# Moving the down weight casts, inverse roots on ScalarE, and residuals added by DMA in an eight-core encoder block

## The diff under test

Five things change.

- The sixteen casts `wdS <- w_down` move from units 4 to 34 of up (every second unit) to units 33 to 108 (every fifth), so into the third part.
- The inverse roots of all norms: instead of Sqrt on ScalarE and a reciprocal on VectorE, ScalarE computes the logarithm and then the exponential of -0.5 times it.
- The residuals `x` and `r1`: instead of a load into a small tile (`xc`, `xd`) and an addition on GpSimd, a DMA on GpSimd's queue adds the HBM data to the SBUF tile (`accum_op=ALU.add`), with at most four under way; the `r1` of the last group is added by such DMAs for chunks 0, 2, 4, 6, 8, 10, by GpSimd for 1, 3, 5, 7, 9, 11, and by VectorE for 12 to 15 (before: VectorE for every third chunk, GpSimd for the rest).
- The space of `xd` serves as two more result rows, so the rows rotate through 10 pairs and not 9.
- The loads of the last group's `r1` go to other places, and wait less.

```diff
+    rows.append([at("row18", [128, TW], F32, RA + 16512), at("row19", [128, TW], F32, RA + 19264 + 7584 + 2752)])
...
-            e.activation(out=rs0[t % 2][:], in_=bank(7)[:, 0:TN], func=AF.Sqrt,
+            e.activation(out=rs0[t % 2][:], in_=bank(7)[:, 0:TN], func=AF.Ln,
                          bias=cvec[:, C_EPS:C_EPS + 1]).then_inc(act_done, T.mark(act_done, ("root", t)))
+            p.wait_ge(act_done, ("root", t))
+            e.activation(out=rs0[t % 2][:], in_=rs0[t % 2][:], func=AF.Exp, scale=-0.5).then_inc(
+                act_done, T.mark(act_done, ("rs", t)))
...
                 if name == "squares 2":
-                    square_of(mix[:, c, :], key, c, name, [(pool_done, ("r1", key[1], c))])
+                    square_of(mix[:, c, :], key, c, name, [(add_x[c % 4], (key[1], c))])
...
-                             func=AF.Sqrt, bias=cvec[:, C_EPS:C_EPS + 1]).then_inc(
+                             func=AF.Ln, bias=cvec[:, C_EPS:C_EPS + 1]).then_inc(
                     act_done, T.mark(act_done, ("root", name, g, t)))
+            r = rstdD if name == "ff norm" else rstd
+            p.wait_ge(act_done, ("root", name, g, 1))
+            e.activation(out=r[:], in_=r[:], func=AF.Exp, scale=-0.5).then_inc(
+                act_done, T.mark(act_done, ("rstd", name, g)))
...
-            e.reciprocal(out=rs0[t % 2][:], in_=rs0[t % 2][:]).then_inc(dve_done, T.mark(dve_done, ("rs", t)))
...
-                e.reciprocal(out=r[:, ts], in_=r[:, ts]).then_inc(
-                    dve_done, T.mark(dve_done, ("rstd", name, g, t)))
...
                 if k >= 2:
                     p.wait_ge(put_h2[k % 2], (g, k - 2))
                 else:
-                    p.wait_ge(pool_done, ("r1", g, 15))
+                    for c in range(12, 16):
+                        p.wait_ge(add_x[c % 4], (g, c))
...
-            if c % 3 == 2:
+            if c not in BY_DMA and c not in BY_POOL:
...
+    BY_DMA, BY_POOL = (0, 2, 4, 6, 8, 10), (1, 3, 5, 7, 9, 11)
...
+        def add_input(g, c):
+
+            p.wait_ge(dve_done, ("r1 stt", g, c))
+            if c >= 4:
+                p.wait_ge(add_x[c % 4], (g, c - 4))
+            src_ = x[:, 2 * g * 16 * TN:(2 * g + 2) * 16 * TN].rearrange("p (t k n) -> p t k n", t=2, k=16)[:, :, c, :]
+            e.dma_start(out=mix[:, c, :].rearrange("p (t n) -> p t n", t=2), in_=src_, accum_op=ALU.add).then_inc(
+                add_x[c % 4], T.mark(add_x[c % 4], (g, c), 16))
+
+        def add_r1_to(g, c):
+
+            p.wait_ge(dve_done, ("out stt", g, c))
+            if g == 0 and c == 0:
+                p.wait_ge(put_r1, 2)
+            before = ADDED.index((g, c)) - 4
+            if before >= 0:
+                p.wait_ge(add_r1[before % 4], ADDED[before])
+            s_ = add_r1[ADDED.index((g, c)) % 4]
+            o = (g * 16 + c) * TW
+            e.dma_start(out=row(g, c)[:], in_=r1S[:, o:o + TW], accum_op=ALU.add).then_inc(s_, T.mark(s_, (g, c), 16))
...
-                if k == "U" and (i - U0) % 2 == 0 and 0 <= (i - U0) // 2 - 2 < 16:
-                    cast_down((i - U0) // 2 - 2)
+                late = i - U0 - 3 * EARLY
+                if k == "U" and late >= 0 and late % 5 == 0 and late // 5 < 16:
+                    cast_down(late // 5)
```

More of the change, by code:

```diff
@@ L302, in build_program @@
     assert AP_ + 22080 + 3 * 8192 <= VV - 2752
-    xc = [at("xc0", [128, TW], F32, VV - 2752), at("xc1", [128, TW], F32, RA + 16512)]
     h2c = [at("h2c0", [128, 4, TN], BF16, VV - 2752), at("h2c1", [128, 4, TN], BF16, RA + 16512)]
@@ L339, in build_program @@
     rows.append([at("row16", [128, TW], F32, DS + 8448 + 2752), at("row17", [128, TW], F32, RA + 19264 + 7584)])
-    xd = [at("xd0", [128, TW], F32, RA + 16512), at("xd1", [128, TW], F32, RA + 19264 + 7584 + 2752)]
+    rows.append([at("row18", [128, TW], F32, RA + 16512), at("row19", [128, TW], F32, RA + 19264 + 7584 + 2752)])
     accD = at("accD", [128, TW], F32, X + 38528 - 11008 + 7584)
@@ L345, in build_program @@
     assert RA + 19264 + 7584 + 5504 <= WV + 12288 and X + 38528 - 11008 + 7584 + 2752 <= X + 38528
-    spare = ((NU - 3) - D0) % 3
     last = [X + 38528 + c * 2752 for c in range(8)] + [HT + c * 2752 for c in range(3)]
-    last += [AP_ + spare * 11264 + c * 2752 for c in range(4)]
-    r1p = [at(f"r1p{c}", [128, TW], F32, o)[:] for c, o in enumerate(last)] + [xd[0][:]]
+    r1p = {c: at(f"r1p{c}", [128, TW], F32, last[n])[:] for n, c in enumerate((1, 3, 5, 7, 9, 11, 12, 13, 14, 15))}
     def row(g, c):
-        return rows[(g * 8 + c // 2) % 9][c % 2]
+        return rows[(g * 8 + c // 2) % 10][c % 2]
     def d_rhs(f, v, k):
@@ L381, in build_program @@
     got_bp, got_ap = sem("got_bp"), sem("got_ap")
-    got_xc = [sem("got_xc0"), sem("got_xc1")]
     put_h, put_c8 = sem("put_h"), sem("put_c8")
@@ L390, in build_program @@
     put_act = [sem(f"put_act{g}") for g in range(3)]
-    put_row = [sem(f"put_row{q}") for q in range(9)]
-    got_xd = [sem("got_xd0"), sem("got_xd1")]
+    put_row = [sem(f"put_row{q}") for q in range(10)]
+    add_x = [sem(f"add_x{i}") for i in range(4)]
+    add_r1 = [sem(f"add_r1{i}") for i in range(4)]
     put_r1, put_h2 = sem("put_r1"), [sem("put_h20"), sem("put_h21")]
@@ L1165, in wait_ff_free @@
         k, g, a, b = UNITS[i]
-        n = g * 8 + b - 9
+        n = g * 8 + b - 10
         if a == 0 and n >= 0:
-            p.wait_ge(put_row[n % 9], (n // 8, 2 * (n % 8) + 1))
+            p.wait_ge(put_row[n % 10], (n // 8, 2 * (n % 8) + 1))
         elif a == 0:
@@ L1210, in vector_program @@
                 dve_done, T.mark(dve_done, ("square sum", t)))
-            p.wait_ge(act_done, ("root", t))
-            e.reciprocal(out=rs0[t % 2][:], in_=rs0[t % 2][:]).then_inc(dve_done, T.mark(dve_done, ("rs", t)))
-            p.wait_ge(dve_done, ("rs", t))
+            p.wait_ge(act_done, ("rs", t))
             for k in range(16):
@@ L1523, in post_piece @@
             if what == "r1":
-                p.wait_ge(dve_done, ("rstd", "mix norm", g, 1))
+                p.wait_ge(act_done, ("rstd", "mix norm", g))
                 for c in arg:
@@ L1531, in post_piece @@
                 k = arg
-                p.wait_ge(dve_done, ("rstd", "r1 norm", g, 1))
+                p.wait_ge(act_done, ("rstd", "r1 norm", g))
                 if k >= 2:
@@ L1543, in post_piece @@
             else:
-                if what == "mean":
-                    roots("ff norm", g)
-                p.wait_ge(dve_done, ("rstd", "ff norm", g, 1))
+                p.wait_ge(act_done, ("rstd", "ff norm", g))
                 for c in arg:
@@ L1590, in vector_program @@
                     d_pieces(0, (3, 5, 4, 6))
[L1591 to L1595, removed]
                 if UNITS[i][0] == "G" and UNITS[i][2]:
@@ L1610, in vector_program @@
                     u_pieces(1, (5, 3, 4))
-        roots("ff norm", 2)
         for c in range(16):
             if c == 0:
-                p.wait_ge(dve_done, ("rstd", "ff norm", 2, 1))
+                p.wait_ge(act_done, ("rstd", "ff norm", 2))
             out_stt(2, c)
-            if c % 3 == 2:
+            if c not in BY_DMA and c not in BY_POOL:
                 p.wait_ge(got_r1p, 0)
@@ L1620, in vector_program, with added @@
                     dve_done, T.mark(dve_done, ("out", 2, c)))
[L1623 to L1631, removed]
+    BY_DMA, BY_POOL = (0, 2, 4, 6, 8, 10), (1, 3, 5, 7, 9, 11)
+    ADDED = [(g, c) for g in range(2) for c in range(16)] + [(2, c) for c in BY_DMA]
+    def added(g, c):
+        if g < 2 or c in BY_DMA:
+            return add_r1[ADDED.index((g, c)) % 4], (g, c)
+        return (pool_done if c in BY_POOL else dve_done), ("out", g, c)
     def gpsimd_program(e):
@@ L1818, in post_piece @@
                 for c in arg:
[L1819 to L1823, removed]
+                    add_input(g, c)
             elif what in ("mean", "out"):
                 for c in arg:
[L1826 to L1830, removed]
+                    add_r1_to(g, c)
+        def add_input(g, c):
[15 more added lines that the diff above has]
+            e.dma_start(out=row(g, c)[:], in_=r1S[:, o:o + TW], accum_op=ALU.add).then_inc(s_, T.mark(s_, (g, c), 16))
         for step in STEPS:
@@ L1868, in gpsimd_program @@
                     sum_square("squares", ("B", g), oc)
-        p.wait_ge(got_r1p, 0)
-        for c in range(16):
-            if c % 3 != 2:
+        for c in range(12):
+            if c in BY_DMA:
+                add_r1_to(2, c)
+            else:
+                p.wait_ge(got_r1p, 0)
                 p.wait_ge(dve_done, ("out stt", 2, c))
@@ L1975, in sync_program @@
         branch_inputs(0)
[L1977 to L2009, removed]
         def post_piece(i):
@@ L2017, in post_piece @@
                 for c in arg:
-                    if c < 14:
-                        residuals_upto(NX["B", g, c] + 2)
-                    p.wait_ge(pool_done, ("r1", g, c))
+                    p.wait_ge(add_x[c % 4], (g, c))
```

(16 more changed lines are left out.)

## The program it belongs to

```python
def rmsnorm(x, g):
    y = x * lax.rsqrt(jnp.mean(x * x, axis=-1, keepdims=True) + EPS)
    return y * g

h = rmsnorm(r, mix_pre_g)
z = h @ w_in + b_in                # q, k, v, forget logits, pool input, two gates
A = forgetting_attention(q, k, v, logf)
P = multiscale_pool(u, pool_w, pool_scale)
m = sigmoid(g_attn) * (A @ w_attn_o) + sigmoid(g_pool) * (P @ w_pool_o)
r = r + rmsnorm(m @ w_out, mix_post_g)
h = rmsnorm(r, ffn_pre_g)
a = causal_dwconv(h @ w_up, conv_w, conv_b)       # width 3
gate, val = jnp.split(a, 2, axis=-1)
r = r + rmsnorm((gelu(gate) * val) @ w_down, ffn_post_g)
return r[:, N_META:]
```

## Where the time went without the edit

| | |
|---|---|
| time, median of 3 runs | 3876.53 us (3867.94 to 4165.99) |
| the profiled execution: its time, its span | 3865.87 us, 3864.1 us |
| TensorE busy, share of the span | 3276.0 us, 85% |
| VectorE busy | 2367.9 us, 61% |
| ScalarE busy | 1350.2 us, 35% |
| GpSimd busy | 841.3 us, 22% |
| DMA, software queue: share of 16 engines | 32.4%, 198.76 MB |
| chain that ended last | PE 67%, DMA 11%, DVE 11%, issue 5%, POOL 3%, ACT 2% |

### Its profile

One profiled execution on the slowest core, in us unless ns is written; L12 is line 12 of the kernel. 1 busy time (PEld: TensorE's weight loads), 2 busy tenths in 40 slices (PEclk: granted clock), 3 DMA queues, 4 the chain that ended last, 5 costly groups with the idle time before them and its releaser, 6 DMA issues.

```text
span 3864.1 us, 61619 instructions; the slowest of 8 cores (3827.2 to 3864.1 us)
## 1 busy us (share of the span) xinstructions
PE 3276.0 (85%) x21614; PEld 2103.2 (54%) x21685; DVE 2367.9 (61%) x3504; ACT 1350.2 (35%) x2312; POOL 841.3 (22%) x936
## 2 busy tenths in 40 slices
PE   3589989964999798989877577999999998989894
PEld 1255555632665465656544344666666665656563
DVE  3555445533451864466177466888888875677766
ACT  2225555533223222322333233555555551211111
POOL 0010101131223632552352010110111100132324
PEclk9799999986999899999988788999999998999997
DMA  9832211105677878778679889333333315465553
GB/s 172 140 55 56 46 46 43 32 27 132 109 122 157 183 146 179 150 164 167 124 158 148 140 114 146 68 63 67 66 67 66 66 46 201 177 205 210 201 182 147
DMA packets 144878, 462.57 MB, mean 120 GB/s; under 512 B 15800, under 2 KB 57016, under 8 KB 134456
## 3 DMA queue, kind: packets, MB, share of 16 engines
q0 software_dynamic: 48800, 198.76, 32.4%
q1 hardware_dynamic: 88864, 190.66, 17.2%
q10 hardware_dynamic: 6912, 69.21, 4.9%
HBM read 574.95 MB, written 105.43 MB: 176 GB/s over the span
## 4 chain that ended last, share of the span: by engine, by line
PE 67%; DMA 11%; DVE 11%; issue 5%; POOL 3%; ACT 2%; DVEq 0%; SPq 0%; POOLq 0%; ACTq 0%
PE ps L644 43%; PE ps L454 7%; PE ps L724 5%; PE ps L676 5%; PE ps L461 3%; DMA src<-w_up 2%; DMA h2S<-h2c 2%; PE ps L587 2%; PE ps L516 1%; DMA xt<-x 1%; DMA pS<-pst 1%; DVE hT L1215 1%; DMA slabP<-w_out 1%; DVE da L1419 1%; POOL sA L1679 1%
## 5 line engine op out<-in xcount | busy, mean ns | idle before, releaser
L910 ACT ACTIVATE cp<-ps 128x344 f32<-128x344 f32 x684 | 310.3, 456 | 1176.2 <-PE ps L644 525.6
L644 PE MATMUL ps<-us,src 128*128 128x344 bf16 x2112 | 366.2, 318 | 93.1 <-ACT cp L910 92.7
L454 PE MATMUL ps<-hT,slabA 128*128 128x344 bf16 x2304 | 402.2, 318 | 18.6 <-ACT ub L812 12.6
L644 PE MATMUL ps<-ur,sums 128*128 128x344 bf16 x2112 | 358.5, 313 | 61.5 <-DVE up L1447 61.5
L644 PE MATMUL ps<-ur,src 128*128 128x344 bf16 x2112 | 363.2, 316 | 0.0
L1288 DVE TENSOR_TENSOR T<-ps,cq 128x512 f32<-128x512 f32 (+4 forms) x360 | 216.1, 604 | 227.6 <-PE ps L516 153.9
L874 ACT ACTIVATE PT<-T,negc 128x512 bf16<-128x512 f32 (+4 forms) x360 | 234.4, 654 | 290.8 <-DVE T L1288 130.4
L644 PEld LDWEIGHTS ps<-us,src 128*128 128x128 bf16 x2112 | 208.6, 100 | 209.4 <-issue 103.7
L1447 DVE TENSOR_TENSOR up<-ps,cp 128x344 f32<-128x344 f32 x396 | 202.0, 512 | 175.3 <-ACT cp L910 144.0
L454 PEld LDWEIGHTS ps<-hT,slabA 128*128 128x128 bf16 x2304 | 226.9, 100 | 139.0 <-issue 27.9
L644 PEld LDWEIGHTS ps<-ur,sums 128*128 128x128 bf16 x2112 | 208.8, 99 | 169.5 <-issue 64.1
(11 more groups left out here) (159 smaller groups left out, 5671.3 us busy)
## 6 DMA issues: line engine op xcount, KB each, us to landing
dsrc<-wdS ACTq DMA_DIRECT2D x48, 1408.0 KB, 6.4
src<-w_up POOLq DMA_DIRECT2D x55, 768.0 KB, 7.6
src<-w_g POOLq DMA_DIRECT2D x48, 768.0 KB, 9.0
slabP<-w_ap POOLq DMA_DIRECT2D x48, 512.0 KB, 7.4
slabP<-w_out POOLq DMA_DIRECT2D x48, 512.0 KB, 5.5
actS<-st SPq DMA_DIRECT2D x66, 344.0 KB, 3.2
wdS<-w_down POOLq DMA_DIRECT2D x16, 1408.0 KB, 22.9
xt<-x SPq DMA_DIRECT2D x6, 2752.0 KB, 26.9
```

The costliest lines, as they stand in the source:

```text
L454: ins = e.matmul(bank(n % 2)[:, 0:TN], lhsT=slabA[slot_of(slab)][:, k, :], rhs=hT[:, k, t * TN:(t + 1) * TN], start=(k == 0), stop=(k == 15))
L644: ins = e.matmul(bank(bk)[:, 0:TN], lhsT=wt[:, k * 128:(k + 1) * 128], rhs=rhs, start=(k == 0 and which in (1, 5, 2)), stop=(k == n - 1), ...
L910: e.activation(out=cp[m - 1][:], in_=bank(i % 2)[:, 0:TN], func=AF.Copy).then_inc(act_done, T.mark(act_done, (f"copy {m}", i)))
```

## Expected

The prediction took the kernel as bound by transfers where the down weight casts sit. Gains of 120 (early up), 20 (gates), 10 (down and end) and zero (roots) gave 3876 - 150, about 3730 us; 8 times in 10 between 3670 and 3805.

## Measured

Faster: a run takes 4.8% less time than it did.

The changed kernel takes 3687.48 us, the median of 4 runs, where the kernel before takes 3876.62 us: a ratio of 0.9516 with a 95% interval of 0.9494 to 0.9538, or 189 us less. In some executions, of any kernel here, one die ran at a lower granted clock and took longer; they are left out of every ratio, and where only one or two undisturbed executions of an experiment exist, their times are given in place of a median.

A forecast was written before the change was run, and what follows sets the result against it.

The forecast's parts named there:

- this mechanism: First two parts of up: down weight casts fill the DMA engines there; moved to the third part, they cost nothing.
- the 345 us: Forecast time of the first two parts of up, 465 us before, once the casts are moved.
- those 120 us: Gain forecast for the first two parts of up, from 465 to 345 us, by moving the casts.
- strongest other side: Up: accumulating DMAs queue behind casts, ScalarE waits and holds PSUM copies; eats 130 us, leaves 3860 us; no separate chance given.
- No cost in the third part: Third part of up: two thirds of DMA time is free and TensorE waits for nothing, so moved casts cost nothing.
- The additions on GpSimd: Removing them frees VectorE after each w_out stage and in down: 20 us for gate stages, 10 us for down and end.
- The roots: All norms: VectorE reciprocals of 2.25 us become short ScalarE work with more table loads, zero net.

## Afterwards

### Why the prediction was right, and where it was off

**The main cause.** The sixteen casts of the down weights stood in a stretch that the DMA engines already filled. With these casts alone moved into the third part of up the kernel took 3781.55 us in place of about 3872, the first two parts of up 366 us in place of 447 (means of the eight cores); with them alone put back into the changed kernel it lost 95 us again. In the third part a DMA share of 0.54 leaves TensorE at 275.99 of 276 us. The prediction had this mechanism. It put the two early parts at 345 us on the slowest core, and they take 346.

**Whose gain it was.** That the 345 us came out so well is in part luck, for the prediction gave all of those 120 us to the casts. The casts alone brought about 100 us on the slowest core of the kernel before (468 to 366 us) and 81 us in the mean of the cores. Another 24 us of the mean come with the other changes, and in full only with the casts gone: the first part of up took 300 us before, 304 with the DMA residuals alone, 297 with the roots alone, 269 with the casts alone moved, and 244 with all changes. By its units about 16 of these 24 us are the residual DMAs' (units with norm and residual at 12 to 13 us for about 15), and most of the rest the roots'. The prediction had named the danger on its strongest other side, an accumulating DMA queued behind a cast with ScalarE waiting for it. It is real: with the casts put back ScalarE waited 24.3 us in all for these DMAs, which took 13 to 15 us to land behind a cast. In the changed kernel it waits 2.6 us, as the same change takes the casts of the down weights out of their way.

**No cost in the third part.** The prediction counted none for the casts there, which is nearly so: the part is 6 us longer, 824 for 818 us. With the casts alone moved it is 4 us longer, with them alone put back 5 us shorter, so most of it is theirs. 3 to 4 us lie in the second unit of that part, 12.9 for 9.5 us, right behind the unit that issues the first of the moved casts; with half of each cast moved this unit takes 9.9 us and the part 818.

**The additions on GpSimd.** Right in mechanism, too small in size: 20 us were put down for the gate stages and 10 for down and the end, and these lost 35 and 33 us. With the residual DMAs alone they lost 27 and 16 us, with the roots alone 7 and 12 us. With GpSimd's additions cut to 8 of 688 columns, and nothing else changed, the kernel took 37 us less, and a VectorE operation in the units of up that hold the mixer's norm and residual took 928 ns in place of 2136, another 935 ns in place of 1977, together 2.25 us for each such unit. The units themselves, about 15 us long before, take 12 to 13 us with the residual DMAs where no cast is in the way, 2.5 us less. In the trace of the kernel before no compute engine waits for an addition to `mix`, so there what the additions cost was VectorE's time. In down they also stand on the chain, before the store of the row (2.27 us at one turn of a group), and there the two are not told apart. The Trainium skill, page "SBUF — State Buffer", section "SBUF: two separate sides", says that VectorE operations with two SBUF inputs and GpSimd operations that read SBUF take turns at a shared pair of ports, and that the loser is blocked for the whole instruction. The trace agrees in size: the operation was 1.21 us longer beside a GpSimd addition of 2.2 us, and a third one stays at 1.6 us, for 0.93 in other units, beside the sum of squares of 1.64 us that remains on GpSimd.

**The roots: the step that failed.** The prediction had short ScalarE work with more table loads, zero net. That zero is what failed. With the roots alone changed the kernel took 34 us less (ratio 0.9913; 27 us in the mean of the cores). The table loads did not become more, 15 for 16, at 1283 ns each. And the reciprocal of 2.3 us stands on the chain: at the start six times between root and scaling, where an exponential of 0.50 us now stands, 7.5 us in all; in down at each turn of a group, where two reciprocals and the scalings behind them kept VectorE from the tile that TensorE waited for. From the chains of the kernel before and of the changed one, at the start:

```profile
148.21 0.56 ACT rs L850
...
148.86 2.31 DVE rs L1212
```

```profile
143.81 0.56 ACT rs L847
...
144.45 0.50 ACT rs L850
```

And TensorE's waits at the first such turn in down, of before, of the kernel with the roots alone changed, and of after:

```profile
PE ps L644 <- DVE row L1447: 9.3, 1, 9.3
```

```profile
PE ps L644 <- DVE row L1452: 4.8, 1, 4.8
```

```profile
PE ps L641 <- DVE row L1449: 4.8, 1, 4.8
```

The Trainium skill, page "ScalarE: Activation LUTs", section "Table sets: the hidden batching unit", says that the logarithm and the exponential lie in one set and the square root in another. By that rule a norm needs no further load for the exponential that follows its logarithm, and the count in the trace agrees, 15 loads with the new form and 16 with the old.

**The sum.** 150 us were forecast, and 189 measured between the medians (178 between the slowest cores of the two profiled executions, 174 in the mean of the cores). About 30 us of what the forecast left out are the roots, put at zero, and 13 us are the residual DMAs' in the gate stages, in down and at the end, which brought 43 us there alone for the 30 put down. Against these stands the mean of the two early parts of up, which fell by 104 us and not by 120, and the third part, 6 us longer. In down the parts bring more together than the sum of each alone: residual DMAs 9 us, roots 9 us, all together 24 us. Why they do is only argued: both shorten the same wait of TensorE for VectorE at the turn of a group.

### What to carry to other kernels

Look at the stretch and not at the average: a DMA share near 1 with TensorE waiting, followed by a long stretch at 0.33 with TensorE full, is work in the wrong place, and transfers that nobody waits for can be moved there for little, 4 to 6 us for sixteen casts here. Do not price them by their bytes alone, since taking out half the bytes gave back four fifths of the loss (64 of 81 us); that the price is what exceeds the room left by the products is a reading of this, not shown. An operation of GpSimd that no compute engine waits for is still paid if VectorE slows beside it, and a DMA that replaces it must not stand behind large transfers of the same queue: in the first part of up the residual DMAs gained nothing until the casts were gone. And a short operation is not to be put at zero before the chain is read: a 2.3 us reciprocal between root and scaling was worth about 30 us.

### What the runs showed that was not expected

- An accumulating DMA of 344 KB lands about as soon as a plain store of that size (what it takes of the DMA engines was not measured): from 1880 to 2020 us of the changed kernel it lands in 6.6 us at the median, the store of the same tile in 6.2 us. These are the issues of that stretch:

```profile
mix<-x POOLq DMA_DIRECT2D x16, 344.0 KB, 6.6
r1S<-mix SPq DMA_DIRECT2D x16, 344.0 KB, 6.2
```

- Issuing one keeps GpSimd for 1.6 us at the median, not far from the 2.2 us of the addition that it replaces, but VectorE does not slow beside it: in the units of up with norm and residual the two operations that had slowed, and a third, take 927 to 934 ns.
- The granted clock followed the waits, 0.82 with whole casts in the second part of up, 0.94 with half of each, 1.00 with none, so a stretch bound by transfers pays twice (by the time of a matmul, 163 and 148 ns with and without the casts, some 9 of 49 us were clock).
- After the change the gate stages are nearest to the limit of the transfers: the DMA share rose from 0.79 to 0.92 there, and VectorE's wait for the weights `src<-w_g` beside group 1 from 3.7 to 18.4 us.
